# Neighbourhood attention: each pair's transposes split into two halves around the second scores and the value products, with two buffers for the transposed blocks

### Which function is being tuned?

```python
def neighbourhood_attention(p_ctx, p_lat, q_gain, k_gain, rpb, pos_r, pos_c, need_ctx):
    ...
    def one_row(r):
        ...
        s_win = jnp.einsum('bhjqd,bhrjkd->bhjqrk', q_row, k_blk) * scale
        ...
        s_win = jnp.where(in_win[:, :, None, :], s_win + bias, NEG_INF)
        s_ctx = jnp.einsum('bhjqd,bhld->bhjql', q_row, kc_h) * scale
        s_all = jnp.concatenate([s_win.reshape(s_win.shape[:4] + (n_win,)), s_ctx], axis=-1)
        prob = jax.nn.softmax(s_all, axis=-1)
        ...
        o = (jnp.einsum('bhjqrk,bhrjkd->bhjqd', p_win, v_blk)
             + jnp.einsum('bhjql,bhld->bhjqd', p_ctx, vc_h))
```

### Which lines change?

Step p had, on TensorE: first scores of pair p, value products of pair p - 2, second scores of pair p, and all transposes of pair p - 1. It now has: first scores of pair p, transposes of side 0 of pair p - 1, second scores of pair p, value products of pair p - 2, and transposes of side 1 of pair p - 1. VectorE's copies are divided in the same way, with the copy of side 0 ahead of the reciprocal. The SBUF buffer of turned blocks is doubled, and copies wait for the value products of two pairs before. ScalarE's order is kept: both copies of pair p - 1, then both exponentials of pair p. The amount of computation is the same.

```diff
--- before.py
+++ after.py
@@ -676,8 +676,10 @@
                 m = nc.tensor.matmul(K.psum[:, sbanks[2 * (u % 2) + par], :n], q, k, start=True, stop=True)
             m.then_inc(sem["scored"], 1)
 
-        def turn(p):
+        def turn(p, side):
             for c, (par, j0, n, who) in enumerate(chunks_of[p], first[p]):
+                if par != side:
+                    continue
                 eng.wait_ge(sem["exped"], 2 * p + par + 1)
                 if c >= 2:
                     old = flat[c - 2][3]
@@ -697,7 +699,7 @@
             for j in range(n_keys):
                 for par in range(2):
                     nc.tensor.matmul(K.psum[par * HD:(par + 1) * HD, mbank, :P], pairs[p][par].values[j],
-                                     pt_sb[:, par, j * P:(j + 1) * P], start=(j == 0), stop=(j == n_keys - 1))
+                                     pt_sb[:, p % 2, par, j * P:(j + 1) * P], start=(j == 0), stop=(j == n_keys - 1))
             for par in range(2):
                 m = nc.tensor.matmul(K.psum[par * HD:(par + 1) * HD, mbank, P:2 * P], inv[:, p % 2, par:par + 1].broadcast_to([P, HD]),
                                      K.ident[:], start=True, stop=True)
@@ -708,15 +710,17 @@
             if p < n_pairs:
                 for g in range(nseg - 1):
                     score(p, g)
-            if p >= 2:
-                yield (p + 0.25) / steps
-                mix(p - 2)
-            yield (p + 0.5) / steps
+            if 1 <= p <= n_pairs:
+                turn(p - 1, 0)
+            yield (p + 0.25) / steps
             if p < n_pairs:
                 score(p, nseg - 1)
+            yield (p + 0.5) / steps
+            if p >= 2:
+                mix(p - 2)
             yield (p + 0.75) / steps
             if 1 <= p <= n_pairs:
-                turn(p - 1)
+                turn(p - 1, 1)
 
     def vector(eng, sem):
         link = Chain(eng, sem["v"])
@@ -748,23 +752,28 @@
             eng.wait_ge(sem["mixed"], p + 1)
             take(p, K.psum[:, mbank, :P], K.psum[:, mbank, P:2 * P], link).then_inc(sem["taken"], 1)
 
+        def copy_side(p, side):
+            for c, (par, j0, n, who) in enumerate(chunks_of[p], first[p]):
+                if who == 1 and par == side:
+                    eng.wait_ge(sem["turned"], c + 1)
+                    if p >= 2:
+                        eng.wait_ge(sem["mixed"], p - 1)
+                    nc.vector.tensor_copy(pt_sb[:, p % 2, par, j0 * P:(j0 + n) * P], K.psum[:, tbanks[c % 2], :n * P]).then_inc(sem["copied_dve"], 1)
+
         for p in range(steps):
             yield (p + 0.2) / steps
             if p < n_pairs:
                 mask(p)
-            yield (p + 0.5) / steps
+            yield (p + 0.4) / steps
             if 1 <= p <= n_pairs:
+                copy_side(p - 1, 0)
                 invert(p - 1)
+            yield (p + 0.6) / steps
             if p >= 2:
                 take_pair(p - 2)
             yield (p + 0.9) / steps
             if 1 <= p <= n_pairs:
-                for c, (par, j0, n, who) in enumerate(chunks_of[p - 1], first[p - 1]):
-                    if who == 1:
-                        eng.wait_ge(sem["turned"], c + 1)
-                        if p >= 2:
-                            eng.wait_ge(sem["mixed"], p - 1)
-                        nc.vector.tensor_copy(pt_sb[:, par, j0 * P:(j0 + n) * P], K.psum[:, tbanks[c % 2], :n * P]).then_inc(sem["copied_dve"], 1)
+                copy_side(p - 1, 1)
 
     def scalar(eng, sem):
         for p in range(n_pairs + 1):
@@ -773,9 +782,9 @@
                 for c, (par, j0, n, who) in enumerate(chunks_of[p - 1], first[p - 1]):
                     if who == 0:
                         eng.wait_ge(sem["turned"], c + 1)
-                        if p >= 2:
-                            eng.wait_ge(sem["mixed"], p - 1)
-                        nc.scalar.activation(pt_sb[:, par, j0 * P:(j0 + n) * P], K.psum[:, tbanks[c % 2], :n * P], ACT.Copy).then_inc(sem["copied_act"], 1)
+                        if p >= 3:
+                            eng.wait_ge(sem["mixed"], p - 2)
+                        nc.scalar.activation(pt_sb[:, (p - 1) % 2, par, j0 * P:(j0 + n) * P], K.psum[:, tbanks[c % 2], :n * P], ACT.Copy).then_inc(sem["copied_act"], 1)
             yield (p + 0.9) / steps
             if p < n_pairs:
                 eng.wait_ge(sem["maxed"], p + 1)
@@ -3551,7 +3560,7 @@
                 (24, rope(nc, K, tiles[:8], S, cos, sin, range(4, 8))), over=100), table=LOG_EXP)
         inputs.close()
         with ExitStack() as p4:
-            s_sb, pt_sb, stat = sb("n_s", [P, 2, 2, 6 * P], p4), sb("n_pt", [P, 2, 6 * P], p4), sb("n_stat", [P, 20], p4)
+            s_sb, pt_sb, stat = sb("n_s", [P, 2, 2, 6 * P], p4), sb("n_pt", [P, 2, 2, 6 * P], p4), sb("n_stat", [P, 20], p4)
             weave(nc, "na", neighbourhood(nc, K, q, k, v, mix_n, table, none, s_sb, pt_sb, stat),
                   rwkv_early(nc, K, p_mix, kk, v_T, g_T, up_w, 7))
         pn.close()
```

### Where does the old version spend its time?

How to read it: one execution, slowest core, us unless ns; L and a number is a source line. 1 busy time by engine, 2 the same in 40 slices (tenths; PEclk the granted TensorE clock), 3 DMA queues, 4 the chain that set the end, 5 groups by cost and what they waited for, 6 DMA issues and landing times. The chain is left out here.

```text
span 2366.6 us, 35458 instructions
## 1 busy us (share of the span) xinstructions
PE 2160.0 (91%) x15150; PEld 1313.7 (56%) x15150; DVE 919.5 (39%) x1894; ACT 512.5 (22%) x1038; POOL 120.8 (5%) x152
## 2 busy tenths in 40 slices
PE   8999999988998999999999887896896899999995
PEld 3446575445776335575875454694693554444442
DVE  6650064325333013268225656646636222111102
ACT  1000251131122012332113445323322101000001
POOL 0000000003320000000000000210210000000001
PEclk9999999999999999999999999899997899999997
DMA  4222201100101962111131000000004899999996
GB/s 155 80 73 78 71 2 45 56 30 27 29 29 45 387 225 64 51 48 36 36 130 36 1 1 28 2 2 27 2 3 175 367 420 424 425 425 426 424 424 240
DMA packets 52717, 328.42 MB, mean 139 GB/s; under 512 B 5969, under 2 KB 10705, under 8 KB 34257
## 3 DMA queue, kind: packets, MB, share of 16 engines
q1 hardware_dynamic: 51408, 321.94, 34.9%
q0 software_dynamic: 1152, 4.19, 0.5%
HBM read 311.43 MB, written 14.68 MB: 138 GB/s over the span
## 5 line engine op out<-in xcount | busy, mean ns | idle before, releaser
L3287 PE MATMUL psum<-m_ring,m_xg 128*64 128x512 f32 x1024 | 229.6, 604 | 15.5 <-issue 14.4
L246 PE MATMUL psum<-h,wring 128*128 128x512 f32 (+1 forms) x448 | 172.4, 534 | 9.9 <-PEq L93 4.8
L548 PE MATMUL psum<-x,wring 128*128 128x512 f32 x384 | 167.8, 600 | 7.3 <-DVE x L366 7.3
L3287 PEld LDWEIGHTS psum<-m_ring,m_xg 128*64 128x64 f32 x1024 | 78.0, 139 | 163.8 <-issue 162.5
L548 PEld LDWEIGHTS psum<-x,wring 128*128 128x128 f32 x384 | 73.9, 193 | 100.3 <-issue 91.5
L3272 PEld LDWEIGHTS psum<-m_sel,m_htok 128*128 128x128 f32 x1024 | 119.5, 196 | 13.7 <-issue 12.2
L246 PEld LDWEIGHTS psum<-h,wring 128*128 128x128 f32 x448 | 83.9, 194 | 76.7 <-issue 63.9
L3272 PE MATMUL psum<-m_sel,m_htok 128*128 128x128 f32 x1024 | 123.8, 281 | 1.4 <-DVE m_sel L3263 1.4
L3312 PE MATMUL psum<-m_ring,m_hid_t 128*64 128x512 f32 x512 | 113.4, 595 | 0.7 <-ACT m_hid_t L3415 0.7
L3297 DVE TENSOR_TENSOR m_hid<-rstd,psum 64x512 f32<-64x512 f32 x32 | 22.1, 691 | 230.2 <-ACT rstd L3293 230.2
L2376 PE MATMUL psum<-h,wring 128*128 128x256 f32 (+1 forms) x288 | 96.5, 486 | 1.3 <-PEq L93 1.2
(11 more groups left out here) (586 smaller groups left out, 3549.3 us busy)
## 6 DMA issues: line engine op xcount, KB each, us to landing
m_ring<-in_w_gate SPq DMA_DIRECT2D x32, 2048.0 KB, 25.4
m_ring<-in_w_up SPq DMA_DIRECT2D x32, 2048.0 KB, 27.4
m_ring<-in_w_down SPq DMA_DIRECT2D x64, 1024.0 KB, 25.5
wring<-in_w1f SPq DMA_DIRECT2D x60, 512.0 KB, 3.5
ada_ring<-in_w_ada SPq DMA_DIRECT2D x12, 2048.0 KB, 10.2
wring<-in_w2f SPq DMA_DIRECT2D x31, 512.0 KB, 3.5
expert_rows<-tmp SPq DMA_DIRECT2D x16, 512.0 KB, 26.2
wring<-in_w1v SPq DMA_DIRECT2D x12, 512.0 KB, 3.5
```

The lines of the kernel that those rows point to most:

```text
L246: return nc.tensor.matmul(place(t, out), lhs, rhs, start=(k == 0), stop=(k == KD - 1))
L548: m = nc.tensor.matmul(K.psum[:, banks[t % 4]], ws.weights(first + t, k), h[:, k], start=(k == 0), stop=(k == KD - 1))
L3287: m = nc.tensor.matmul(K.psum[i * SLOTS:(i + 1) * SLOTS, UP + s], W.xg[:, k, s], w[:, k], start=(k == 0), stop=(k == KD - 1))
```

### What were the times without the change?

| quantity | before |
|---|---|
| time, median of 3 runs | 2380.32 us (2380.14 to 2380.55) |
| profiled execution: its own time | 2368.45 us |
| profiled execution: span of the trace | 2366.6 us |
| mean granted TensorE clock | 0.958 |
| busy TensorE matmuls / weight loads | 91% / 56% of the span |
| busy VectorE / ScalarE / GpSimd | 39% / 22% / 5% of the span |

### What was expected?

TensorE was taken to bound the attention stage. Steps falling by about 0.66 us, 16 steps by 10.6 us, were taken as 11 us saved, giving 2369.5 us, range 2363.5 to 2376 us.

### Did it help?

Change in run time: -0.86%.

The kernel became faster, and by about twice what was forecast: 2356.48 us (median of 4 runs, 2349.55 to 2361.20) against 2380.44 us (2380.14 to 2382.93), a ratio of 0.9914 with a 95% interval of 0.9889 to 0.9939. The forecast was 2369.5 us, range 2363.5 to 2376.

The account below looks back on a forecast made before the run.

Parts of the forecast that it names:

- TensorE bounds the stage: Attention stage: TensorE sets its time, idle 16.3 us before the transposes, 9.4 behind ScalarE's copies and 6.3 behind VectorE's.
- A new wait appears: Transposes of side 0 wait for the exponential behind ScalarE's copy; chain 5.19 us, about 5.3 us a step with signals.
- A step falls by 0.66 us, 16 steps by 10.6 us: Attention steps: each falls from 5.96 us to about 5.3 us, so 16 steps save 10.6 us; 11 us taken.
- RWKV work was counted only where it might hold up the new order: Steps with woven RWKV work on ScalarE ahead of the exponential were to save less; no separate size given.
- First and last pairs save less: First and last pairs of the attention stage were to save less than 0.66 us a step; no separate size given.
- The way to a slower kernel: Some 1.3 us before side 0's transposes every step, first and last pairs losing 2 us: about 2385 us; chance of slower 0.06.

### Why the prediction had one cause of two and too small a gain

A step here is the time from the first scores of one pair to those of the next; the attention stage has 15 steps and a tail. The first comparison has four runs of each kernel, the second 23 of the kernel before and 6 of the changed one.

The main cause of the outcome: with both parts of the change together, TensorE no longer waits for the copies of one side's transposed blocks before it transposes the other side. Its idle time behind those copies fell from 15.7 to 0.4 us, and the attention stage from 115.7 to 101.9 us (100.6 in a second trace). Neither part lowers the time clearly by itself: the doubled buffer in the old order took 2378.33 us (ratio 1.0007, interval 0.9988 to 1.0025), the new order with one buffer 2374.06 us (0.9989, 0.9974 to 1.0004), the two together 2356.48 us (0.9914, 0.9889 to 0.9939).

The second cause is the RWKV work that is woven into the attention, which had held up the old order. With that work run behind the attention instead, steps 3 to 15 are 8.5 us shorter in the new order than in the old; with it woven they are 15.4 us shorter. By what TensorE did, the 13.9 us of the stage are 8.7 us of idle time before its transposes (16.3 to 7.6 us, of which 6.9 are a new wait for exponentials), 2.9 us of idle time before the woven RWKV matmuls (3.5 to 0.6 us), 2.2 us of busy time (93.6 to 91.5 us) and 0.1 us elsewhere.

Point by point:

- *TensorE bounds the stage, and its idle time lies almost wholly before the transposes, behind the copies.* Right as to the largest part and its cause, but 16.3 of 22.1 us is not almost all: 3.5 us more lay in two stops before woven RWKV matmuls (1.74 and 1.78 us), which the prediction passed over. The Trainium skill (Perfetto Trace Analysis, Identifying Performance Opportunities) says that the same gap, repeated on the engine that should be saturated, can mean too little SBUF or PSUM for the next tile. This trace agrees, with 0.56 us before the second half of most pairs; but doubling the SBUF buffer alone left 15.4 us of idle time before the transposes, as the wait was for the two PSUM banks.
- *A new wait appears, for the exponential behind ScalarE's copy, and a step becomes about 5.3 us.* Right: 5.37 us, with 6.9 us of new idle time behind the exponentials in the stage. TensorE's own work in a step, put at about 5.1 us, came to 5.05 us (5.37 less the wait of 0.32). With the second scores moved ahead of the transposes of side 0 that wait was gone and the work itself shorter: an undisturbed step took 4.78 us, and the kernel 2350.64 us, against 2358.45 us for the changed kernel in the same comparison.
- *A step falls by 0.66 us, 16 steps by 10.6 us, with disturbed steps adding some 0.4 us net.* This term was mis-sized. The step read from the trace, 5.96 us, was the shortest of its kind in the kernel before: steps 3 to 12 took 5.96 to 7.14 us, 6.68 us in the mean. Without the woven RWKV work the old order runs at 5.97 us and the new at 5.37 us, so that 0.60 us is right for an undisturbed step. With the woven work steps 3 to 12 fell by 0.86 us each, 8.6 us in ten steps.
- *RWKV work was counted only where it might hold up the new order.* This was the larger omission: what it cost the old order was put at nothing. In steps 13 to 15 TensorE stood 1.74 us for an RWKV copy on VectorE and 1.78 us at the next RWKV product, and after the first stop its granted clock fell to half for nearly 7 us. In the new order those waits are 0.49 us and nearly nothing, the clock stayed at 1.00, and the three steps fell from 25.4 to 18.7 us: 6.8 us, nearly half of the stage's gain. Most of this comes with the order: with one buffer the three steps took 20.5 us at a clock of 1.00.
- *First and last pairs save less.* Right, and more so: the first two steps lost 0.6 us at the same clock of 0.84 as before (1.8 us in the trace where the clock was 0.57), and the tail gained 0.3 us.
- *The way to a slower kernel, a new wait of 1.3 us in every step.* It did not come: the new wait is 0.32 us in an undisturbed step. The 2385 us named for it do not follow from its terms either, as no gain in the steps and 2 us more for the first and last pairs give 2382 us.
- *Start from 2380.3 us, with a range of 12.5 us.* The three runs of before lay within 0.4 us, but the profiled one took 2368.45 us and later runs 2363.7 to 2382.9 us. The range made no room for that. (2380.3 less the 11 us taken is 2369.3 us, and the forecast said 2369.5.)

The sum of the stage: 8.6 us (steps 3 to 12) + 6.8 (steps 13 to 15) - 1.8 (steps 1 and 2) + 0.3 (tail) = 13.9 us, and 15.1 us with the second trace of the changed kernel. A second trace of the old order, with the doubled buffer, had a stage of 120.4 us, with 4.3 of its 4.7 us more in steps where the clock was low, so the stage's gain lies between 13.9 and 19.8 us over the pairs of traces.

The fall of the time was 24.0 us in the first comparison and 18.3 us in the second. With 13.9 us alone the time would have been 2366.5 us, inside the range; the other 10 us of the first comparison are more than the stage of its two traces accounts for. Some of it is the few runs: with 23 and 6 runs the median of before is 3.7 us lower and that of the changed kernel 2.0 us higher. At the same mean granted clock the changed kernel lies 14 us below the kernel before, by a straight line through the 33 listed runs of both (an estimate with a standard error of 1 us), and the rest of the 18.3 us goes with the clock, which differs from run to run. Ahead of the stage, with the same instructions, the traces range from 1319.8 to 1325.9 us, and behind it from 925.6 to 935.3 us in both orders alike. So part of the 24.0 us is chance, and how the rest divides in the timed runs stays open.

That the 1.74 us stop made the clock fall is read from the order of rows in both traces of the old order, and was not tried by itself; without the woven work, and so without the stop, the clock of the old order stayed at 1.00 in those steps. Behind the second stop, of 1.78 us, the clock fell in one of the two traces only.

### What carries over to other kernels?

When two halves of a job share the same PSUM banks, put other work of the same engine between the halves, and check that the buffer behind the copies is free at that point: here the new order needed the second buffer, and neither alone gave a clear gain in time (ratios 0.9989 and 1.0007). In a loop with other work woven in, size the gain from the mean of the steps, and look at the longest of them, not at the cleanest one. An order that shortens one engine's waits also changes when the woven work finds its operands ready; look for stops of TensorE in the old order, since the clock can fall behind them: here it did behind stops of 1.74 us (twice of twice) and 1.78 us (once of twice).

### What was not expected of the hardware?

After one stop of 1.74 us and further short waits, TensorE's granted clock went from 1.00 to 0.50 for nearly 7 us in the kernel before. Behind the next stop, of 1.78 us, it stayed at 1.00 there, while it fell a second time in the other trace of the old order. In the changed kernel a stop of 0.49 us at the same work was followed by no fall, and with one buffer in the new order neither was one of 1.35 us. The Trainium skill (TensorE: Matmul & The Clock Gate, What's actually happening) describes the lower of the two clocks as the default state, which activity releases; these traces agree as far as the fall came at a stop. At the upper clock the steps repeat to 0.01 us from trace to trace (58.15 and 58.14 us for ten steps), while whole runs of one kernel, where there were more than four, spread over 11 to 18 us, the faster ones at a higher mean clock.
